# Attention weights turned by a product with a diagonal matrix of reciprocal row sums

**Profile.** One profiled execution on the slowest core, in us unless ns is written; L12 is line 12 of the kernel. 1 busy time (PEld: TensorE's weight loads), 2 busy tenths in 40 slices (PEclk: granted clock), 3 DMA queues, 4 the chain that ended last, 5 costly groups with the idle time before them and its releaser, 6 DMA issues.

```text
span 1807.3 us, 29551 instructions
## 1 busy us (share of the span) xinstructions
PE 1761.2 (97%) x10046; PEld 1439.7 (80%) x10046; DVE 917.9 (51%) x1890; ACT 900.2 (50%) x1412; POOL 1348.4 (75%) x776
## 2 busy tenths in 40 slices
PE   9989999979999999999999999999999999999997
PEld 7768888867888897788888977788888977788886
DVE  4565764663554554454455664454546665441112
ACT  6456443656444545654445455554446445554443
POOL 7369997526988697678888873688886894678884
PEclk9999999999999999999999999999999999999999
DMA  7768876525878554367877452368774562346552
GB/s 273 194 201 264 267 245 197 156 77 181 295 245 263 179 164 156 118 192 227 263 252 222 155 173 94 105 214 274 254 248 152 173 210 94 117 153 197 186 186 69
DMA packets 268425, 347.27 MB, mean 192 GB/s; under 512 B 20264, under 2 KB 181416, under 8 KB 268328
## 3 DMA queue, kind: packets, MB, share of 16 engines
q1 hardware_dynamic: 265152, 339.40, 58.7%
q10 hardware_dynamic: 3176, 6.62, 1.3%
HBM read 342.20 MB, written 1.64 MB: 190 GB/s over the span
## 4 chain that ended last, share of the span: by engine, by line
PE 89%; DVE 5%; ACT 3%; issue 1%; DMA 1%; POOL 0%; SPq 0%; ACTq 0%; DVEq 0%; POOLq 0%
PE bank L2454 24%; PE bank L2456 23%; PE bank L2455 23%; PE bank L2593 3%; PE bank L3194 2%; PE bank L2522 1%; PE bank L2524 1%; PE bank L2523 1%; PE bank L3184 1%; PE bank L3233 1%; PE bank L2617 1%; PE bank L2577 0%; ACT wh L845 0%; DVE X L1563 0%; ACT xf L929 0%
## 5 line engine op out<-in xcount | busy, mean ns | idle before, releaser
L808 POOL TENSOR_TENSOR wl<-raw,wh 128x1024 fp32r<-128x1024 f32 x300 | 732.1, 2452 | 103.7 <-ACT wh L1025 78.9
L2454 PE MATMUL bank<-wh,xh 128*128 128x512 f32 (+1 forms) x1590 | 624.1, 393 | 9.3 <-POOL wl L796 2.5
L2456 PE MATMUL bank<-wl,xh 128*128 128x512 f32 (+1 forms) x1590 | 611.6, 385 | 0.0
L2455 PE MATMUL bank<-wh,xl 128*128 128x512 f32 (+1 forms) x1590 | 610.4, 384 | 0.0
L795 POOL TENSOR_TENSOR wl<-raw,wh 128x512 fp32r<-128x512 f32 (+1 forms) x232 | 310.6, 1339 | 322.2 <-ACT wh L845 311.6
L1025 ACT ACTIVATE wh<-raw 128x1024 fp32r<-128x1024 f32 x270 | 286.6, 1062 | 427.1 <-PE bank L2456 413.7
L2454 PEld LDWEIGHTS bank<-wh,xh 128*128 128x128 f32 x1590 | 299.0, 188 | 71.9 <-issue 7.2
L845 ACT ACTIVATE wh<-raw 128x1024 fp32r<-128x1024 f32 (+2 forms) x268 | 274.9, 1049 | 156.4 <-PE bank L2456 86.6
L2456 PEld LDWEIGHTS bank<-wl,xh 128*128 128x128 f32 x1590 | 298.7, 188 | 60.8
L2455 PEld LDWEIGHTS bank<-wh,xl 128*128 128x128 f32 x1590 | 299.4, 188 | 55.1
L796 POOL TENSOR_TENSOR wl<-raw,wh 128x512 fp32r<-128x512 f32 (+1 forms) x232 | 310.9, 1340 | 0.0
(11 more groups left out here) (416 smaller groups left out, 2014.0 us busy)
## 6 DMA issues: line engine op xcount, KB each, us to landing
raw<-in_w_ffn_in SPq DMA_DIRECT2D x264, 256.0 KB, 3.0
raw<-in_w_in SPq DMA_DIRECT2D x224, 256.0 KB, 3.0
arena<-in_w_mod SPq DMA_DIRECT2D x76, 512.0 KB, 5.2
raw<-in_w_ffn_out SPq DMA_DIRECT2D x132, 256.0 KB, 3.5
raw<-in_l_w_gate SPq DMA_DIRECT2D x88, 256.0 KB, 3.7
raw<-in_l_w_up SPq DMA_DIRECT2D x88, 256.0 KB, 4.5
raw<-in_l_w_down SPq DMA_DIRECT2D x88, 256.0 KB, 4.2
raw<-in_w_o SPq DMA_DIRECT2D x48, 256.0 KB, 2.9
```

What stands on the lines that cost most here:

```text
L808: nc.gpsimd.tensor_tensor(wl[:, s, :], raw[:, s, :], words(wh)[:, s, :], ALU.subtract)\
L2454: mm(dst, x_hi, w_hi, start=first, stop=False, skip_group_check=True)
L2455: mm(dst, x_lo, w_hi, start=False, stop=False, skip_group_check=True)
L2456: return mm(dst, x_hi, w_lo, start=False, stop=last, skip_group_check=True)
```

**Timings so far.**

- time, median of 3 (lowest to highest): 1811.31 us (1809.18 to 1813.39)
- the profiled execution: 1809.05 us, its span 1807.3 us
- TensorE, products: 1761.2 us busy (97%)
- TensorE, weight loads: 1439.7 us busy (80%)
- VectorE: 917.9 us busy (51%)
- ScalarE: 900.2 us busy (50%)
- GpSimd: 1348.4 us busy (75%)
- chain that ended last: PE 89%, DVE 5%, ACT 3%
- granted TensorE clock, mean: 0.997

**Computes.**

```python
def softmax_attn(q, k, v):
    s = jnp.einsum('bgrqd,bgkd->bgrqk', q, k).astype(jnp.float32) * SCALE
    p = jax.nn.softmax(s, axis=-1).astype(v.dtype)
    return jnp.einsum('bgrqk,bgkd->bgrqd', p, v)

# na_latent: x, local heads (a window of x beside all of the context)
p = jax.nn.softmax(jnp.concatenate([s_win, s_ctx], axis=-1), axis=-1).astype(v.dtype)
p_win = p[..., :kh * GRID_W].reshape(b, h, rows, GRID_W, kh, GRID_W)
p_ctx = p[..., kh * GRID_W:]
o = jnp.einsum('bhrwju,bhrjud->bhrwd', p_win, vg) + jnp.einsum('bhrwl,bhld->bhrwd', p_ctx, v_ctx)

# each block, behind the attentions
merged = jax.nn.sigmoid(ga) * (ya @ w_pa) + jax.nn.sigmoid(gb) * (yb @ w_pb)
return merged @ w_o
...
```

**Patch.** The turn of the weights (a transpose) becomes a matrix product with a diagonal matrix, which turns them and scales each query's weights by the reciprocal of its row sum in one instruction. ScalarE makes one such matrix a unit, 128 by 128 float32, from the identity, and the turn waits for it in place of the exponential. VectorE takes the reciprocals of two units in each step instead of four in every other one. The spread of the reciprocals, its two turns for each pair of heads and the multiplication of the output are gone.

```diff
--- before.py
+++ after.py
@@ -446,7 +446,12 @@
             kT[s], vv[s] = view("b2", 4, SEQ), gates[:, :, 512:1024] if s == XS else view("b2", TT, 512)
             gkT[s], gv[s] = view("b2", GKV, SEQ), view("b2", TT, P)
         v_windows = view("b2", len(WINDOWS), 512)
-        kdup, rspread = xf[:, :, 0:2 * P], xf[:, :, 2 * P:]
+        kdup = xf[:, :, 0:2 * P]
+
+        def root_diag(u):
+
+            return xf[:, u // 2 % 2, 2 * P + P * (u % 2):3 * P + P * (u % 2)]
+
         m2 = view("b2", TT, D, at=bias_at)
         early = gates[:, 0, :].rearrange("p (t d) -> p t d", t=TT)
         gain2 = gates[:, 1, 0:D]
@@ -566,6 +571,7 @@
         uq_ev, bu_done, x_state, y_state, z_gelu, z_glu, z_sig = (
             sem(n) for n in ("uq_ev", "bu_done", "x_state", "y_state", "z_gelu", "z_glu", "z_sig"))
 
+        at_diag = sem("at_diag")
         at_sc, at_max, at_exp, at_p, at_rinv, at_tr, at_ev, at_pv, at_y = (
             sem(n) for n in ("at_sc", "at_max", "at_exp", "at_p", "at_rinv", "at_tr", "at_ev", "at_pv", "at_y"))
 
@@ -1373,14 +1379,18 @@
                     act.wait_ge(at_max, g + 1)
                     if u >= 4:
                         act.wait_ge(at_tr, g - 3)
-                    if u >= 8 and u % 4 == 0:
-                        act.wait_ge(at_rinv, 2 * MH + 8 * ("c0", "x0", "x1").index(name) + u // 4 - 1)
                     nc.scalar.activation(p_slots[u % 4][:, 0:keys], unit_bank(u)[:, 0:keys], ACT.Exp,
                                          bias=nmax[:, g % 4:g % 4 + 1], accum_out=rsum2[:, u % 8:u % 8 + 1])\
                       .then_inc(at_exp, 1)
 
+                def diagonals(i):
+                    act.wait_ge(at_rinv, 2 * MH + STEPS * n + i + 1)
+                    for u in (2 * i, 2 * i + 1):
+                        nc.scalar.activation(root_diag(u), ident, ACT.Copy, scale=rinv2[:, u % 8:u % 8 + 1]).then_inc(at_diag, 1)
+
                 exps(0)
                 exps(1)
+                diagonals(0)
                 if s == XS:
                     act.wait_ge(evac, plan.tile_no[f"in_{name}"] + PRELUDE)
                     for g in range(len(WINDOWS) // 2, len(WINDOWS)):
@@ -1404,6 +1414,8 @@
                     if i == 5:
                         evac_qk(name, s, 0, 1)
                     hi_until(tiles[5] + LEAD + i + RING)
+                    if i + 1 < STEPS:
+                        diagonals(i + 1)
                 act.wait_ge(evac, plan.tile_no[f"in_{name}"] + 9)
                 for t in range(TT):
                     nc.scalar.activation(gates[:, t, :], gates[:, t, :], ACT.Sigmoid).then_inc(gate_sig, 1)
@@ -2311,25 +2323,18 @@
                     v.tensor_reduce(nmax[:, g % 4:g % 4 + 1], unit_bank(u)[:, 0:keys], AX_X, ALU.max, negate=True)\
                      .then_inc(at_max, 1)
 
-                def sums(c):
-                    dve.wait_ge(at_exp, u0 + 4 * c + 4)
-                    if c >= 2:
-                        dve.wait_ge(at_pv, head_at[name] + 2 * c - 2)
-                    at = 4 * (c % 2)
-                    step(v.reciprocal(rinv2[:, at:at + 4], rsum2[:, at:at + 4]))
-                    settle()
-                    v.tensor_copy(rspread[:, c % 2, :].rearrange("p (u d) -> p u d", d=HD),
-                                  spread(rinv2[:, at:at + 4].unsqueeze(2), 4, HD)).then_inc(at_rinv, 1)
+                def reciprocals(i):
+                    dve.wait_ge(at_exp, u0 + 2 * i + 2)
+                    at = 2 * (i % 4)
+                    v.reciprocal(rinv2[:, at:at + 2], rsum2[:, at:at + 2]).then_inc(at_rinv, 1)
 
                 def output(c):
                     dve.wait_ge(at_pv, head_at[name] + 2 * c + 2)
-                    o, pv, inv = O[:, SEQ * c:SEQ * c + SEQ], bank[6][:, 0:SEQ], bank[6][:, SEQ:]
+                    o, pv = O[:, SEQ * c:SEQ * c + SEQ], bank[6][:, 0:SEQ]
                     if s == XS and c < NAH // 2:
                         o = o.rearrange("p (r g j) -> p g r j", r=4, g=4)
-                        pv, inv = (b.rearrange("p (g r j) -> p g r j", r=4, g=4) for b in (pv, inv))
-                    step(v.tensor_copy(o, pv))
-                    settle()
-                    v.tensor_tensor(o, o, inv, ALU.mult).then_inc(at_y, 1)
+                        pv = pv.rearrange("p (g r j) -> p g r j", r=4, g=4)
+                    v.tensor_copy(o, pv).then_inc(at_y, 1)
 
                 def y_split(pair):
                     dve.wait_ge(at_y, y_at[name] + 2 * pair + 2)
@@ -2338,6 +2343,7 @@
 
                 top(0)
                 top(1)
+                reciprocals(0)
                 for i in range(STEPS):
                     if (LEAD + i) % 4 == 0:
                         g = (LEAD + i) // 4 - 1
@@ -2347,8 +2353,8 @@
                         top(2 * i + 3)
                     if i >= 2 and i % 2 == 0:
                         output(i // 2 - 1)
-                    if i % 2:
-                        sums(i // 2)
+                    if i + 1 < STEPS:
+                        reciprocals(i + 1)
                     if i >= STEPS - 4 and i != STEPS - 2:
                         y_split((i - STEPS + 5) // 2)
                     next(norm, None)
@@ -3189,9 +3195,10 @@
                 def weights_turn(i):
                     for e in range(2):
                         u = 2 * i + e
-                        pe.wait_ge(at_exp, u0 + u + 1)
+                        pe.wait_ge(at_diag, 2 * STEPS * ("c0", "x0", "x1").index(name) + u + 1)
                         for kc in range(unit_keys(s, u) // P):
-                            ins = tr(unit_bank(u)[:, kc * P:kc * P + P], p_slots[u % 4][:, kc * P:kc * P + P], ident)
+                            ins = mm(unit_bank(u)[:, kc * P:kc * P + P], p_slots[u % 4][:, kc * P:kc * P + P], root_diag(u),
+                                     start=True, stop=True, skip_group_check=True)
                         ins.then_inc(at_tr, 1)
 
                 def window_values(c):
@@ -3217,9 +3224,6 @@
                     pe.wait_ge(at_ev, u0 + 4 * c + 4)
                     if c >= 1:
                         pe.wait_ge(at_y, y_at[name] + c)
-                    pe.wait_ge(at_rinv, 2 * MH + 8 * ("c0", "x0", "x1").index(name) + c + 1)
-                    for qb in range(2):
-                        tr(bank[6][:, SEQ + qb * P:SEQ + qb * P + P], rspread[:, c % 2, qb * P:qb * P + P], ident)
                     if s == XS and near:
                         window_values(c)
                         return
```

**Effect.**

| | before | after |
|---|---|---|
| time, median of 4 runs each | 1810.59 us | 1847.09 us |
| profiled execution, its span | 1809.05 us, 1807.3 us | 1846.58 us, 1844.8 us |
| TensorE, products | 1761.2 us | 1793.0 us |
| TensorE, weight loads | 1439.7 us | 1470.5 us |
| VectorE | 917.9 us | 895.3 us |

What follows compares the result with a forecast made beforehand. The prediction took TensorE as the limit in the three attention blocks. It added 34 us for products, subtracted 6 for removed turns and added 6 for diagonals: 34 us, less a little slack, so 1843 us, range 1831 to 1855.

Steps and rivals of the forecast that it cites:

- The main cause: At the 288 turns in the attention blocks, each plain f32 product leaves two records, costing 0.117 us more each, 34 us in all.
- The gain from what is removed: On TensorE, 48 turns of the spread reciprocals go: 5 us, plus 1 us for their idle time.
- The 1 us for their idle time: On TensorE, idle time before the 48 removed turns of the spread reciprocals, estimated at 1 us.
- VectorE's copy and multiplication: Work taken from VectorE, busy about half of the span in the attention blocks; claimed worth nothing by itself.
- The cost of the diagonals: Waits behind ScalarE's splits: 1.4 us in the last step, 0.8 us in each block's first, tenths in wide steps; 6 us.
- The way to the other side: In the attention blocks, second records cost nothing and diagonals stay hidden: 1805 us; chance of faster by over 0.2%: 0.04.

**Why the prediction was right, and which of its terms were off.**

1843 us was forecast, in a range of 1831 to 1855, and 1847.09 was measured against 1810.59 before. The main cause of the 36.5 us is the second record of each product in place of a turn; waits for the diagonals add to it. The three attention blocks are called c0 (the context), x0 and x1 (x); each has 16 steps, and "the second turn" is the group of weights that TensorE turns in the second step.

**The main cause was right, and its size for one product too.** The prediction said that a plain f32 product leaves two records where a turn leaves one, 0.222 us against 0.105, 0.117 us more each, 34 us for 288. With the turns replaced by products with the identity and nothing else changed, the kernel went from 1809.9 to 1840.05 us. The period of two steps with 16 products rose from 11.81 to 13.71 us, 0.119 us a product, which is 34.2 us for 288. Measured over the kernel it was 30.1 us, since the longer turns also filled waits that were there, in two places of both blocks of x (x0 and x1). The stretch from the sixth to the seventh turn got shorter (7.51 to 7.39 us) although it holds 6 more records of 0.12 us, so some 0.8 us of its wait was absorbed in each. The stretch from the third to the fourth turn, with 6 more records too, grew from 5.07 and 5.08 only to 5.12 and 5.11 us, as the wait of 0.65 us for VectorE's copy of a projection was absorbed. That makes 3.0 of the 4.1 us. With the turns put back and the diagonals still made and waited for (which leaves the weights unscaled), 1812.09 us was measured, 35 us under the changed kernel. The second record is what makes the change slow.

The Trainium skill, "FP8 and Floating Point Precision", section "TensorE Precision Notes", states four passes through the array for true FP32. The trace agrees on the time, by this estimate: the projections' records (operands stored as fp32r, 512 columns) follow each other at 0.23 us, so at 0.058 us for 128 columns, and four passes of that are 0.23 us, where a product took 0.222. The number of passes isn't seen, as the trace has two records for a product, and that the passes rather than the two weight loads set the 0.222 us was not tested. A turn, at 0.105 us, must not be taken for one such pass: four times its time would have made the change cost 91 us.

**The gain from what is removed was put too small: this step failed.** The prediction gave 6 us, 48 turns at 0.105 us plus 1 us. Leaving the reciprocals, their spread, its turns and the multiplication of the output out of the kernel before took it from 1809.9 to 1800.28 us, 9.6 us. The turns are 5.6 of them. The 1 us for their idle time was too small: TensorE had waited for the spread for 0.8 us beyond its turns in x0 and in x1 each, idle time that the line of the weight loads names issue. And the prediction called VectorE's copy and multiplication worth nothing by themselves, as VectorE is busy about half of the span. With less work there, a wait of TensorE for another copy of VectorE's went as well, between the third and the fourth turn, 0.7 us in each of x0 and x1.

**The cost of the diagonals was put too small too, and in the wrong places.** The prediction gave 6 us, 1.4 us in the last step and 0.8 us in the first step of each block, with tenths in the wide steps. With the turns put back and the diagonals kept, against the kernel with neither spread nor diagonals, it is 1812.1 - 1800.3 = 11.8 us, the reciprocals of two units a step included. In the wide steps nothing was added: their 0.33 us before the turn had been there as issue time. In the first step nothing either. The waits stand at the second turn of each block (1.55, 1.91 and 2.46 us), at the seventh (1.56 to 1.69 us) and, smaller than foreseen, at the last (0.28, 0.93 and 0.93 us), in c0, x0 and x1 in this order. The cause is ScalarE's order, as the prediction said for the last step alone: the second turn has three splits of weight chunks in front of its diagonals, 2.96 us, and the seventh a copy of the far heads' queries or keys, for which ScalarE itself waits 1.90 us on TensorE, and a split. Moving the diagonals directly behind the exponentials brought the ratio to the kernel before from 1.0205 to 1.0155, 9.1 us, and all these waits over 0.39 us but one of 0.75 us were gone. It stayed 27.6 us slower than the kernel before.

**That the sum held is in part luck: its misses cancel.** Measured part by part: 30.1 for the product alone where 34 were forecast, -9.6 for the removal where -6, +11.8 for the diagonals where +6, 32.3 us where the sum was 34 and the forecast 2 us below it. Together they cost 36.5. The traces say the same: from the first to the last turn of the three blocks the parts add up to 28.9 - 7.9 + 11.3 = 32.2 us, and the changed kernel has 36.3. Two things cover the 4 us between. The waits on VectorE in x0 and x1 can be gained only once, but the product alone absorbed 1.5 us of them in each and the removal took them away as well: 3.0 us. And in the changed kernel's profiled execution the 2.46 us without work at x1's second turn were followed by 3 us at half the granted clock: from the first to the third turn x1 took 15.45 us and x0 13.30, 2.15 us more, of which 0.55 us is the longer wait itself. With the turns put back, the wait there was 2.20 us (2.30 in x0), the granted clock stayed at 1.00 and the turn behind took its ordinary 0.64 us. That this fall comes in each execution was not tested.

**The way to the other side** was that the second records cost nothing and the diagonals stay hidden, 1805 us. Both halves are refuted, the first by the 30.1 us of the product alone, the second by the 11.8 us of the diagonals.

**What to carry to other kernels.**

On an engine that is the limit, scaling folded into a turn isn't free: count the records an instruction of that type leaves elsewhere in the same trace, and their spacing, before trading 288 turns for products to save 48. When an engine off the critical path gets a new task whose result the limiting engine waits for, look for the steps where its queue is longest, not for the average step, and count what it waits for itself; one move in the order was worth 9 us here. Work taken from an engine that is half idle can still end a wait: look for the places where the limiting engine waits for it. A sum of terms that comes out right proves none of them: three terms were priced by three kernels, and two, forecast at 6 us each, measured 9.6 and 11.8.

**What the runs showed of the hardware.**

- A plain f32 product of 128 by 128 by 128 is two records in the trace, where a turn of the same shape is one. The records follow each other at 0.111 us (16 in 1.86 us, less one load of 0.19 us, over 15), and a product adds 0.119 us to the period over a turn.
- The name that the profile gives an idle time can mislead both ways. The 0.33 us before a turn is issue time in the kernel before; with the diagonals it is put down to ScalarE in some steps and kept its size. And 1.01 us named issue was for the most part a wait on VectorE: 0.8 us of the stretch, beyond the turns' own time, went when the spread did.
- The scaled copy that makes one diagonal took 0.40 us on ScalarE and two in a row 0.70 us. The Trainium skill, "ScalarE: Activation LUTs", section "What ACT_TABLE_LOAD costs", gives 186 ns and 0.833 ns an element, 93 ns more for an operand that is one value a partition, 386 ns here as an estimate, and about 93 ns of overlap for the next one; the trace agrees (386 ns at the shortest, 402 at the median).
